# First norm of a two-layer decoder trunk: part of its affine and squares on GpSimd, tokens and four modulation tiles stored as tiles in HBM, value blocks in another order with four store buffers

## The diff under test

- The token tiles come from a new input, xtile, in which each tile is contiguous (8 KB for each partition, before 1 KB pieces), and the first four modulation tiles from w_first (16 KB for each partition, before 2 KB pieces).
- Squares: DVE does six of the eight feature slices and GpSimd two. Affine: ACT does five of the eight and GpSimd three.
- The order of the opening: three squares instead of five stand ahead of the first affine, squares run three tiles ahead, and 1/rms two. A ninth stage holds tile 15. SyncE lets modulation tile 1 pass before token tile 2, and tile 3 before token tile 3.
- Value blocks go block by block (all residues of block 0, then of block 1); unit 0's first four value groups are threaded into the norm. A store of kept values is one transfer of up to four residues, and the first four stores have a buffer each.

```diff
@@ -165,12 +165,11 @@
             last[x] = (t0 + n - 1) // 256
-    out = [("sq", 0)]
-    for i in range(4):
-        out += [("sq", i + 1), ("rs", i), ("mod", i)]
-    out.append(("cols", 0))
+        elif x[0] == "v" and x[2] < 4:
+            last[x] = 8 + 2 * x[2]
+    out = [("sq", 0), ("sq", 1), ("rs", 0), ("mod", 0), ("sq", 2), ("rs", 1), ("mod", 1), ("mod", 2), ("mod", 3), ("cols", 0)]
     for tt in range(16):
-        out += [("sq", tt + 5)] * (tt < 11) + [("rs", tt + 4)] * (tt < 12) + [("af", tt)]
+        out += [("rs", tt + 2)] * (tt < 14) + [("af", tt)] + [("sq", tt + 3)] * (tt < 13)
         if tt > 0:
@@ -332,6 +331,8 @@
     cT = din("cT", [D, 1 + NS]).rearrange("(k p) t -> p k t", p=128)
+    xtile = din("xtile", [16, 128, KC, 256])
+    w_first = din("w_first", [4, 128, KC, 512])
     w_mod = din("w_mod", [2, D, 6 * D])
@@ -389,6 +390,8 @@
     sq = [lo.alloc("sq0", [128, KC, 256], BF16)]
+    lo.off = lo.lo + 8192
+    x_last = lo.alloc("x_last", [128, KC, 256], F32)
     lo.off = lo.lo + 8192
@@ -430,6 +433,8 @@
     psm = hi.alloc("psm", [128, 2080], F32)
+    hi.off = m_n1 + 6144 + 4160 + 8192
+    vst += [hi.alloc(f"vst{i}", [128, 4, 128], F32) for i in (2, 3)]
     hi.off = m_n1
@@ -437,6 +442,7 @@
     xstage.append(hi.alloc("xstage7", [128, KC, 256], F32))
+    xstage.append(x_last)
 
@@ -517,7 +523,7 @@
     K_PIECES = [pieces(1888, 2048) + pieces(2048, SEQ), pieces(1504, 1536) + pieces(1536, SEQ), pieces(0, SEQ)]
-    V_BLOCKS = [[(res, a) for res in range(GROUPS[g][1]) for a in range(A_K0[g], 32 // GROUPS[g][1])] for g in range(3)]
+    V_BLOCKS = [[(res, a) for a in range(A_K0[g], 32 // GROUPS[g][1]) for res in range(GROUPS[g][1])] for g in range(3)]
     EDGE = (-1, -1)
@@ -536,6 +542,7 @@
     ORDER += [("V", 23, 8), ("xv", JOBS - 1), ("F", 7, 4), ("M", 7, 3), ("M", 7, 4)]
+    AFF_ACT, SQ_DVE = 5, 6
     CHUNKS = pieces(0, 2080)
@@ -567,8 +574,7 @@
     def vidx(g, res, a):
-        A = 32 // GROUPS[g][1]
-        return res * (A - A_K0[g]) + (a - A_K0[g])
+        return (a - A_K0[g]) * GROUPS[g][1] + res
 
@@ -598,6 +604,13 @@
 
+    def stage(i):
+        return 8 if i == 15 else i % 8
+
+    def keep_buffer(vs):
+
+        return vs if vs < 4 else vs % 2
+
     def by_residue(t, r):
@@ -615,12 +628,13 @@
         const_ld, cs_ld = steps("const_ld", 16), steps("cs_ld", 16)
-        wst_ld, xst_ld, xs_ld = loads("wst_ld", 2), loads("xst_ld", 8), steps("xs_ld", 16)
+        wst_ld, xst_ld, xs_ld = loads("wst_ld", 2), loads("xst_ld", 9), steps("xs_ld", 16)
         ones_set, act_set, dve_set = steps("ones_set"), steps("act_set"), steps("dve_set")
+        sq_pool, aff_pool = steps("sq_pool"), steps("aff_pool")
         sq_done, rstd_done, mul_dve = steps("sq_done"), steps("rstd_done"), steps("mul_dve")
...
         kst_done, vst_done = steps("kst_done"), steps("vst_done")
-        wq_ld, eb_ld, kst_st, vst_st = loads("wq_ld", 2), loads("eb_ld", 2), loads("kst_st", 2), loads("vst_st", 2)
+        wq_ld, eb_ld, kst_st, vst_st = loads("wq_ld", 2), loads("eb_ld", 2), loads("kst_st", 2), loads("vst_st", 4)
         eb_exp, p_done, recip_done, ot_done = steps("eb_exp"), steps("p_done"), steps("recip_done"), steps("ot_done")
@@ -642,7 +656,7 @@
         def norm1_end():
-            return [mm.full.at(("ss", 16)), aff_done.at(15), nsm_done.at("n1")]
+            return [mm.full.at(("ss", 16)), aff_done.at(15), aff_pool.at(15), nsm_done.at("n1")]
 
@@ -690,6 +704,8 @@
                 pe.wait_ge(*sq_done.at(i))
+                if i < 16:
+                    pe.wait_ge(*sq_pool.at(i))
                 for k in range(KC):
@@ -707,6 +723,7 @@
                     pe.wait_ge(*aff_done.at((t0 + n - 1) // 256))
+                    pe.wait_ge(*aff_pool.at((t0 + n - 1) // 256))
                 for k in range(KC):
@@ -745,6 +763,9 @@
                     pe.wait_ge(*w)
+                if u == 0:
+                    pe.wait_ge(*aff_done.at(7 if i < 4 else 15))
+                    pe.wait_ge(*aff_pool.at(7 if i < 4 else 15))
                 for qi, (res, a) in enumerate(V_GROUPS[g][i]):
@@ -1110,8 +1131,8 @@
                     act.wait_ge(*dve_set.at(("As", 0)))
-                for k in range(KC):
-                    ins = act.activation(hT[:, k, i * 256:(i + 1) * 256], xstage[i % 8][:, k, :], AF.Identity, bias=modT[:, 0, k, 0:1],
+                for k in range(AFF_ACT):
+                    ins = act.activation(hT[:, k, i * 256:(i + 1) * 256], xstage[stage(i)][:, k, :], AF.Identity, bias=modT[:, 0, k, 0:1],
                                          scale=Acol[:, 0, k:k + 1])
@@ -1155,12 +1176,19 @@
                     act.wait_ge(*nd.full.at((u - 2, 8)))
+                if i == 0 and u == 1:
+                    act.wait_ge(*vst_st[2].at(2))
+                    act.wait_ge(*vst_st[3].at(3))
                 act.wait_ge(*mm.full.at(("v", u, i)))
...
                     vs = vst_count(u) + sum(any(a == 32 // r - 1 for res, a in x) for x in V_GROUPS[g][:i])
-                    if vs >= 2:
-                        act.wait_ge(*vst_st[vs % 2].at(vs - 2))
-                    act.activation(vst[vs % 2][:, :ng, :], ps, AF.Copy).then_inc(*vst_done.tick(vs))
+                    b = keep_buffer(vs)
+                    if vs < 4:
+                        act.wait_ge(*aff_done.at(15))
+                        act.wait_ge(*aff_pool.at(15))
+                    else:
+                        act.wait_ge(*vst_st[b].at(vs - 4 if vs < 6 else vs - 2))
+                    act.activation(vst[b][:, :ng, :], ps, AF.Copy).then_inc(*vst_done.tick(vs))
                 if ng:
@@ -1444,8 +1472,8 @@
                 if i < 16:
-                    dve.wait_ge(*xst_ld[i % 8].at(i))
-                    x, out = xstage[i % 8][:], sq[i % 2][:]
+                    dve.wait_ge(*xst_ld[stage(i)].at(i))
+                    x, out = xstage[stage(i)][:, :SQ_DVE], sq[i % 2][:, :SQ_DVE]
                 else:
@@ -1454,7 +1482,7 @@
             def scale_tokens(i):
-                x, n = (xstage[i % 8][:], 256) if i < 16 else (xs_sb[:], NS)
+                x, n = (xstage[stage(i)][:], 256) if i < 16 else (xs_sb[:], NS)
                 dve.wait_ge(*rstd_done.at(i))
@@ -1817,10 +1845,29 @@
                     pool.wait_ge(*mm.full.at(("mod",) + MODS[i - 2]))
-                wv = w_mod[l].rearrange("(k p) f -> p k f", p=128)
-                pool.dma_start(out=wst[i % 2][:], in_=wv[:, :, ft * 512:(ft + 1) * 512]).then_inc(*wst_ld[i % 2].tick(i))
-
-            for i in range(4):
+                src = w_first[ft] if i < 4 else w_mod[l].rearrange("(k p) f -> p k f", p=128)[:, :, ft * 512:(ft + 1) * 512]
+                if i == 4:
+                    pool.wait_ge(*mul_dve.at(15))
+                pool.dma_start(out=wst[i % 2][:], in_=src).then_inc(*wst_ld[i % 2].tick(i))
+
+            def square_part(i):
+                pool.wait_ge(*xst_ld[stage(i)].at(i))
+                if i >= 2:
+                    pool.wait_ge(*mm.full.at(("ss", i - 2)))
+                x = xstage[stage(i)][:, SQ_DVE:]
+                pool.tensor_tensor(sq[i % 2][:, SQ_DVE:], x, x, ALU.mult).then_inc(*sq_pool.tick(i))
+
+            def affine_part(i):
+                pool.wait_ge(*mul_dve.at(i))
+                if i == 0:
+                    pool.wait_ge(*mm.act.at(("mod",) + MODS[3]))
+                    pool.wait_ge(*dve_set.at(("As", 0)))
+                for k in range(AFF_ACT, KC):
+                    ins = pool.tensor_scalar(hT[:, k, i * 256:(i + 1) * 256], xstage[stage(i)][:, k, :], Acol[:, 0, k:k + 1],
+                                             modT[:, 0, k, 0:1], ALU.mult, ALU.add)
+                ins.then_inc(*aff_pool.tick(i))
+
+            for i in range(2):
                 load_mod(i)
@@ -1890,7 +1937,15 @@
 
-            load_unit(0)
+            for step in ORDER[:ORDER.index(("own",))]:
+                if step[0] == "sq":
+                    square_part(step[1])
+                elif step[0] == "af":
+                    affine_part(step[1])
+                elif step[0] == "mod" and step[1] < 2:
+                    load_mod(step[1] + 2)
+                    if step[1] == 1:
+                        load_unit(0)
             for w in norm1_end():
@@ -2015,11 +2070,14 @@
             for i in range(16):
-                if i >= 8:
+                if i == 15:
+                    sp.wait_ge(*mm.full.at(("mod",) + MODS[2]))
+                elif i >= 8:
                     sp.wait_ge(*aff_done.at(i - 8))
-                elif i in (2, 4, 6):
-                    sp.wait_ge(*wst_ld[i // 2 % 2].at(i // 2))
-                sp.dma_start(out=xstage[i % 8][:], in_=xT[:, :, i * 256:(i + 1) * 256]).then_inc(*xst_ld[i % 8].tick(i))
+                    sp.wait_ge(*aff_pool.at(i - 8))
+                elif i in (2, 3):
+                    sp.wait_ge(*wst_ld[1].at(2 * i - 3))
+                sp.dma_start(out=xstage[stage(i)][:], in_=xtile[i]).then_inc(*xst_ld[stage(i)].tick(i))
                 if i == 7:
```

(19 more changed lines are left out.)

## The program it belongs to

```python
DIL_GROUPS = ((128, 1), (512, 4), (2048, 16))   # (window, dilation), 8 heads of 128 each
def rms_norm(x, g):
    return x * lax.rsqrt(jnp.mean(x * x, axis=-1, keepdims=True) + EPS) * g

def trunk(x, c, ...):                            # x_prompt (4, 4096, 1024), x_sample (128, 1, 1024)
    for i in range(DEPTH):                       # DEPTH = 2
        mod = silu(c) @ w_mod[i] + b_mod[i]
        sh1, sc1, g1, sh2, sc2, g2 = split(mod, 6)
        h = rms_norm(x, g_mix[i]) * (1 + sc1) + sh1
        if i % 2 == 0:
            out, st = dilated_mixture(h, ...)    # qkv = h @ w_qkv, windowed attention, w_o
        else:
            out, st = conformer_conv(h, ...)
        x = x + g1 * out
        h = rms_norm(x, g_ffn[i]) * (1 + sc2) + sh2
        x = x + g2 * swiglu(h, w_gate[i], w_up[i], w_down[i])
    return rms_norm(x, g_final), ...             # and the last k, v rows of each group's window
```

## Where the time went without the edit

| | before |
|---|---|
| median of 3 runs | 2535.29 us (2533.02 to 2540.76) |
| profiled execution: time / span of its slowest core | 2526.62 us / 2525.1 us |
| spans of the eight cores | 2505.0 to 2525.1 us |
| granted clock of the cores | 0.944 to 0.956 |
| busy, PE / DVE / ACT / POOL | 88% / 36% / 39% / 28% |
| chain that ended last: PE / DMA / ACT / SyncE queue / DVE | 69% / 10% / 6% / 5% / 5% |
| in-place multiply of a token tile by 1/rms (L1460, DVE, 128x2048) | x16, mean 2284 ns |
| load of a token tile, issue to landing (min / median / max) | 5.3 / 8.7 / 27.2 us |
| PE busy, 200 to 280 us | 79.9 of 80 us |

### Its profile

One profiled execution on the slowest core, in us unless ns is written; L12 is line 12 of the kernel. 1 busy time (PEld: TensorE's weight loads), 2 busy tenths in 40 slices (PEclk: granted clock), 3 DMA queues, 4 the chain that ended last, 5 costly groups with the idle time before them and its releaser, 6 DMA issues.

```text
span 2525.1 us, 50559 instructions; the slowest of 8 cores (2505.0 to 2525.1 us)
## 1 busy us (share of the span) xinstructions
PE 2217.9 (88%) x18299; PEld 1280.3 (51%) x18299; DVE 907.7 (36%) x1411; ACT 982.7 (39%) x2078; POOL 709.1 (28%) x862
## 2 busy tenths in 40 slices
PE   1569989999999999589999999978578699999996
PEld 1247666667777667434444444445244244444443
DVE  2813333333443443453221221255534532212222
ACT  1845444444545545344211332253634443212211
POOL 0003443434344443500112111446355001121102
PEclk9779999999999999799999999989789799999998
DMA  9665878774544544642673563455335135725733
GB/s 170 180 101 103 139 120 137 118 134 79 96 86 83 99 77 94 140 100 38 80 102 58 67 86 54 70 79 80 55 55 81 31 51 67 108 51 92 117 67 103
DMA packets 283761, 230.41 MB, mean 91 GB/s; under 512 B 57600, under 2 KB 258816, under 8 KB 283520
## 3 DMA queue, kind: packets, MB, share of 16 engines
q0 software_dynamic: 190816, 151.36, 43.0%
q1 hardware_dynamic: 92704, 75.81, 10.3%
HBM read 336.88 MB, written 33.02 MB: 146 GB/s over the span
## 4 chain that ended last, share of the span: by engine, by line
PE 69%; DMA 10%; ACT 6%; SPq 5%; DVE 5%; issue 4%; POOL 1%; ACTq 0%; DVEq 0%; POOLq 0%
PE ps_b L939 24%; PE ps_b L962 12%; PE ps_b L756 9%; PE ps_b L725 8%; PE ps_b L711 5%; SPq L2109 3%; DMA vout<-vst 2%; DMA Kx<-ckT 2%; SPq L2101 2%; PE ps_b L1006 2%; ACT hT L1114 2%; PE ps_b L804 1%; PE ps_b L778 1%; DMA xstage<-xT 1%; DMA Vx<-cv 1%
## 5 line engine op out<-in xcount | busy, mean ns | idle before, releaser
L939 PE MATMUL ps_b<-hF,wg 128*128 128x512 bf16 x1408 | 332.5, 379 | 1.9 <-ACT hF L1307 1.8
L939 PE MATMUL ps_b<-hF,wu 128*128 128x512 bf16 x1408 | 332.6, 379 | 0.0
L962 PE MATMUL ps_b<-aT,wd 128*128 128x512 bf16 x1408 | 307.1, 379 | 0.2 <-DMA wd<-w_down 0.2
L756 PE MATMUL ps_b<-wq,hT 128*128 128x128 bf16 x4416 | 289.0, 225 | 6.1 <-ACT Vb L1165 3.3
L1649 DVE TENSOR_TENSOR aT<-gsb,ps_b 128x512 bf16<-128x512 f32 x176 | 120.9, 687 | 453.3 <-PE ps_b L939 425.4
L725 PE MATMUL ps_b<-hT,wq 128*128 128x512 bf16 (+2 forms) x1216 | 277.7, 374 | 3.3 <-ACT hT L1114 3.3
L1507 DVE TENSOR_TENSOR Pb<-Pf,Eb 128x512 bf16<-128x512 f32 x192 | 135.8, 707 | 402.1 <-ACT Pf L1177 315.8
L756 PEld LDWEIGHTS ps_b<-wq,hT 128*128 128x128 bf16 x4416 | 273.3, 126 | 6.8 <-issue 6.5
L1325 ACT ACTIVATE gsb<-ps_b 128x512 f32<-128x512 f32 x176 | 105.0, 597 | 373.4 <-PE ps_b L939 373.3
L1928 POOL DMA_DIRECT2D wg<-w_gate x44 | 39.0, 886 | 675.7 <-PE ps_b L939 436.1
L939 PEld LDWEIGHTS ps_b<-hF,wu 128*128 128x128 bf16 x1408 | 137.8, 98 | 166.1
(11 more groups left out here) (214 smaller groups left out, 2986.7 us busy)
## 6 DMA issues: line engine op xcount, KB each, us to landing
wst<-w_mod POOLq DMA_DIRECT2D x24, 1024.0 KB, 16.9
wg<-w_gate POOLq DMA_DIRECT2D x44, 512.0 KB, 5.8
wu<-w_up POOLq DMA_DIRECT2D x44, 512.0 KB, 8.0
wd<-w_down POOLq DMA_DIRECT2D x32, 704.0 KB, 7.3
wq<-wqkv POOLq DMA_DIRECT2D x24, 768.0 KB, 8.5
xstage<-xT SPq DMA_DIRECT2D x16, 1024.0 KB, 8.7
Kx<-ckT POOLq DMA_DIRECT2D x96, 128.0 KB, 3.6
Vx<-cv POOLq DMA_DIRECT2D x96, 128.0 KB, 4.3
```

What stands on the lines that cost most here:

```text
L756: ins = pe.matmul(ps[:, qi * 128:(qi + 1) * 128], hT[:, k, tlo:tlo + 127 * r + 1:r], wq[b][:, k, 256:384], start=(k == 0), stop=(k == KC - 1))
L939: ins = pe.matmul(ps[:], wt[:, k, j % 2 * 128:j % 2 * 128 + 128], hcols(hF, p)[:, k, :], start=(k == 0), stop=(k == KC - 1))
L962: ins = pe.matmul(ps[:], wd[q % 2][:, j, :], aT[:, j, p % 2 * 512:p % 2 * 512 + 512], start=(j == 0), stop=(j == NJ - 1))
```

## Expected

PE was taken to set the time once it runs without gaps, so only the starved opening could gain: affine start about 48, tiles 75, then about 15 us put unit 1 50 us earlier; 2535 - 50 = 2485, predicted 2486, range 2468 to 2508.

## On the chip

Run time stayed within half a per cent, up by 0.35%.

Over 17 executions of either kernel the change makes it slightly slower: 2537.24 us (median) against 2535.29, ratio 1.0035 with a 95% interval of 1.0022 to 1.0047, about 9 us. The prediction was 2486. The profiled execution took 2537.24 us with a span of 2535.7. The medians are of all executions, while the ratios and their intervals leave out those that ran with a lower clock on one die, without which the two medians are 2536.91 and 2528.78 us.

What follows compares the result with a forecast made beforehand.

Steps and rivals of the forecast that it cites:

- The cost of a tile: Opening norm: ACT 3.8, DVE 4.0, GpSimd about 3.6, transfer 4.7 us; taken as 4.7 per tile, 75 for 16.
- the strongest way to the other side: Opening norm: GpSimd and DVE take turns on shared tiles, 7.6 us a tile, 2543 us in all; slower given 0.02.
- The start of the affine: Opening: about 7 MB of tiles loaded in some 40 us, plus 5 of matmuls and columns; about 48 us instead of 72.
- From the last affine to unit 1: End of opening: one q, one k, samples, four value groups, about 15 us without store waits; unit 1 near 138.
- the lead at unit 1 would reach the end: After the opening: PE over 99% busy, so unit 1's 50 us earlier start takes 50 us off the kernel.

## Review

### Why the prediction was wrong

**The main cause: the first norm's tiles come slower (6.9 us each instead of 5.2), because of the new order, and because GpSimd and DVE hold each other up.** In the changed kernel the order sets the pace; once the order is mended, the other takes its place. The two can be laid side by side (time of the last affine in us, mean of the cores, and the ratio to the kernel before):

```
                              squares behind rstd      squares ahead of rstd
GpSimd has a share            153.7, 1.0035 (change)   146.0, 1.0008
GpSimd has none               163.2, 1.0059            136.0, 0.9924
```

Here "squares behind rstd" is the changed order: the square of the next tile stands behind the 1/rms step and the multiply of this one. The changed order and GpSimd's share together turn a kernel that would be 0.76% faster than before into one that is 0.35% slower, about 28 us by the ratios (19 to 37 by their intervals). The traces, one execution of each kernel on two chips, show 17.7 us of it at the last affine (153.7 against 136.0), 18.3 at unit 1 and 12.6 in the mean span, so the size is known only roughly, but each of these covers the 9 us lost. Neither is to blame alone: with GpSimd's share, moving the squares ahead brings only 7.7 us at the last affine, and without it 27.2.

The forecast had unit 1 at 138 us, and it came at 180.4: 31 of these 42 us arise before the last affine (123 forecast, 153.7 measured), the rest between there and unit 1.

- **The cost of a tile (predicted 4.7 us, measured 6.9): this step failed.** The sum took each engine's own work (DVE 4.0, ACT 3.8, GpSimd 3.6) and the transfer of the tile (4.7) and set the time by the largest, as if they overlapped. (GpSimd's five slices at the 0.8 us used there are 4.0 and not 3.6; they took 2.65 us beside an idle DVE. Neither changes the sum.) But the change puts the square of tile i+1 behind the multiply of tile i on DVE, and that multiply needs the square of tile i, its sum on PE and its 1/rms on ACT. One chain for each tile: in the changed kernel it goes square 1.75, sum 1.9, rstd 0.9, multiply 2.3, with gaps 7.4 us from one square's start to the next (86.23 to 93.61 us). DVE waited 36.1 us in all for 1/rms; before it was 0.8. Without GpSimd, moving the squares ahead brought the last affine from 163.2 to 136.0 us and the kernel from 1.0059 to 0.9924 of the time before.
- **GpSimd beside DVE was named as the strongest way to the other side, with both engines taking turns at 7.6 us a tile, the last affine at 170 and 2543 us; the mechanism is real.** That its 2543 is nearer to the measured time than the forecast is luck: the 6.9 us of a tile are the chain above and not the turns. In the changed order it is half hidden, since DVE idles: there the share even gains, because DVE's square shrinks from 2.3 to 1.75 in the chain (last affine at 153.7 against 163.2; in time the two are not apart). With the squares ahead it costs 10 us (146.0 against 136.0): three affines took 1.62 us with DVE idle and 12.57 us beside seven DVE instructions in a row. The Trainium skill, SBUF — State Buffer, section Who interferes with whom, says that a DVE instruction with both inputs in SBUF contends with a GpSimd instruction that reads SBUF, and that the one that comes second is fully blocked. The trace agrees in kind: squares and multiplies read two inputs from SBUF. In extent it goes further: one affine took 6.30 us across a multiply, a square and a second multiply of DVE, not one instruction, and the next ran in 0.55 us as soon as DVE worked on a cast out of PSUM.
- **The start of the affine (predicted 48 us, measured 50.6) was right.** The tiled inputs alone moved it from 68.7 to 59.3. The rest comes with the shorter list of tiles ahead of it and the new gates of the loads, which were not tried apart. The rate from 60 to 80 us rose from 226 to 271 GB/s at the same DMA share of 0.77.
- **From the last affine to unit 1 (predicted 15 us, measured 27): this step failed too.** The stores were gone as foreseen (before the way took 39 us), but the load of modulation tile 4, whose product stands ahead of unit 1, is issued at 158 us when the norm ends and took 21.0 us to land: at a DMA share of 1.05 it shares the engines with unit 1's weights, modulation tile 5 (29.8 us), the store of the kept keys, the bias of the scores (Eb) and the value stores. In the kernel before, the same two loads took 20.8 and 27.4 us from 152.2 and 153.1 on, hidden behind the stores. The forecast took away a wait and did not ask which one ran beside it. When the products of both tiles were moved back, unit 1 began 10 us earlier and unit 2 at the same time (216.9 and 217.1): the loads, not PE's order, held this stretch.
- **That the lead at unit 1 would reach the end failed as well.** Against the kernel before, the changed one is 5.1 us ahead at unit 1, 0.7 ahead at unit 2 and 11.8 behind at unit 12, and it stays there. The forecast read PE as over 99% busy from unit 1 on, from the 80 us up to 280. Behind them the kernel before leaves PE idle for 21.8 of the 345 us up to 625 (mean of the cores), and the changed one for 30.3: there PE does wait for others. From unit 1 to unit 2 the three kernels with the old value part took 31.7 to 32.3 us on the mean of their cores and the others with the new one 36.5 to 38.0 (46.5 with the two products moved back); but in the new ones the loads issued at the end of the norm also have less time before unit 1, so this is not shown to be the stores. In runs on one chip the way from unit 2 to unit 12 took 390.3 and 393.1 us with the old value stores and 395.6 and 397.3 with the new ones, and 401.8 and 403.2 with the new ones and no GpSimd share on another chip. The waits suggest why. ACT's waits for loads and stores from 200 to 625 us, core 3, first the kernel with only the tiled inputs, then the changed one (us in total, times, longest):

```profile
ACT vst L1165 <- DMA vout<-vst: 14.2, 8, 2.6
ACT Eb L1128 <- DMA Eb<-ebias: 8.8, 6, 2.1
```

```profile
ACT Eb L1147 <- DMA Eb<-ebias: 28.2, 7, 5.9
ACT vst L1191 <- DMA vout<-vst: 1.4, 1, 1.4
```

The wait for stores has moved to Eb, queued behind them. That the larger stores cause it was not tried by itself in these units and stays open. Nor is the rest of the 12.5 us between units 2 and 12 settled: the kernel with only the tiled inputs, whose code there is that of before, also lost 4.9 us in that stretch, on another execution.

The ledger, from the ratios: tiled inputs about -5 us, not clear of zero; these with the new gates of the loads and the new value part, without the order and without GpSimd, -19 us; order and GpSimd, +28 us (13 to 18 by the traces); together +9 us. The value part on its own is worth something (with the old block order, stores and two buffers back in the changed kernel the ratio was 1.0121 instead of 1.0035, its interval beginning at 1.0052, from three executions), but its size is known only roughly.

### What to carry to other kernels

When a step is split over more engines, draw the dependences of one tile through the new order before adding up each engine's work: if the step that starts tile i+1 stands behind the step that ends tile i on the same engine, the time of a tile is the sum of the chain and not the largest share, and a stretch in which no engine is over 56% busy, with the DMA share at 0.43, is its sign. Give GpSimd a share of SBUF data only where DVE leaves gaps, or try it with DVE fully busy first. Before counting a removed wait as gained, look for the load that was under way beside it.

### What the runs showed of the hardware

A GpSimd affine of 128x256 takes 0.55 us (x45: median 549 ns) and at most 6.3 us when DVE runs work with two SBUF inputs back to back; it was not served where one such DVE instruction followed the other, and took 0.55 us beside a DVE cast out of PSUM. DVE's multiply, 2.28 us alone, took 3.15 when a GpSimd square was under way as it began.

Longer pieces in HBM (8 and 16 KB instead of 1 and 2 KB for each partition), changed alone, brought 257 GB/s instead of 198 over 20 to 60 us, mean of the eight cores, at a DMA share of 0.99 and 0.97. In the changed kernel, with its other order of loads, it was 225 at 0.92.

With the serial order PE was also granted less clock, though it was not at its full level in the kernel before either. The granted clock from 80 to 100 us, mean of the cores, was 0.61 in the changed kernel and 0.59 without GpSimd, against 0.68 and 0.69 with the squares ahead and 0.74 in the kernel before. On the slowest core of the changed kernel PE was busy for 10.29 of these 20 us at 0.59, nearer to the lower of the two levels (1.2 and 2.4 GHz), and a sum over a tile took 1.86 to 1.88 us there against 1.05 at 137 us.
